# The memory values of a hybrid decoder layer: from mixed memory rows to a split projection in four pieces

### Which function is being tuned?

```
def memory_cross_attention(h_n, mem_n, w_q, w_kv, g_q, g_k, w_o):
    q = split_heads(h_n @ w_q, MEM_HEADS, MEM_HEAD_DIM)
    kv = mem_n @ w_kv
    k = split_heads(kv[..., :D_MEM_ATTN], MEM_HEADS, MEM_HEAD_DIM)
    v = split_heads(kv[..., D_MEM_ATTN:], MEM_HEADS, MEM_HEAD_DIM)
    q = rmsnorm(q, g_q)
    k = rmsnorm(k, g_k)
    sc = jnp.einsum('bhsd,bhmd->bhsm', q, k).astype(jnp.float32) * (MEM_HEAD_DIM ** -0.5)
    p = jax.nn.softmax(sc, axis=-1)
    o = jnp.einsum('bhsm,bhmd->bhsd', p, v.astype(jnp.float32)).astype(h_n.dtype)
    return merge_heads(o) @ w_o
...
        h_n = rmsnorm(h, norm_mem_g[l])
        mem_n = rmsnorm(mem, norm_memtok_g[l])
        h = h + memory_cross_attention(h_n, mem_n, w_q_mem[l], w_kv_mem[l], qnorm_g_mem[l],
                                       knorm_g_mem[l], w_o_mem[l])
```

### What was edited?

V_MEM becomes a split unit like K_MEM. Its halves move in `ORDER` (one ahead of Q_MEM, one behind it), both subtractions go to VectorE, and the projection of the 256 memory rows is made in four pieces (half by tile) at four places of TensorE's program. K_MEM and V_MEM are taken into the room of the raw memory rows. The mixing, the gain, the own projection, one taking and one turn go; eight matmuls of the values by the probabilities take their place, and their output is what O_MEM needs, already turned. `keep_warm(3, 3)` is added ahead of them.

```
-ORDER += [(u, a) for u in (Q_MEM, V_MEM, O_MEM, PEER0, PEER1, PEER2, PEER3) for a in range(2)]
+ORDER += [(V_MEM, 0), (Q_MEM, 0), (Q_MEM, 1), (V_MEM, 1)]
+ORDER += [(u, a) for u in (O_MEM, PEER0, PEER1, PEER2, PEER3) for a in range(2)]
...
-SPLIT = [n for n, (u, _) in enumerate(ORDER) if u in (K_B, K_A, V_B, V_A, K_MEM)]
-DVE_LO = [PLACE[half] for half in ((K_B, 1), (K_A, 0), (V_A, 0), (V_A, 1))]
+SPLIT = [n for n, (u, _) in enumerate(ORDER) if u in (K_B, K_A, V_B, V_A, K_MEM, V_MEM)]
+DVE_LO = [PLACE[half] for half in ((K_B, 1), (K_A, 0), (V_A, 0), (V_A, 1), (V_MEM, 0), (V_MEM, 1))]
...
-        k_mem = sb("k_mem", [P, NT, 512])
-        m_mixed = normed[:, :, 2 * P:6 * P].rearrange("p a (k n) -> p a k n", k=4)
+        k_mem, v_mem = (mem_rows[:, t, :].rearrange("p (s n) -> p s n", s=NT) for t in range(NT))
...
             for u in (OUT0, OUT1):
                 project_own(u, 0, BANK_OF[u], True, True)
+            pe.wait_ge(taken[K_MEM], 1)
+            project_rows(V_MEM, 0, 6, (m_hi, m_lo), (0,))
             turn_sums(1, (taken[OUT0], taken[OUT1]))
+            project_rows(V_MEM, 0, 6, (m_hi, m_lo), (1,))
...
             turn_part(parts_sb[:, 0, :], 2).then_inc(mq_turned, 1)
+            project_rows(V_MEM, 1, 6, (m_hi, m_lo), (0,)).then_inc(v_mem_begun, 1)
             pe.wait_ge(mk_ready, 1)
             pe.wait_ge(mq_ready, 1)
...
             ins.then_inc(m_scores, 1)
+            project_rows(V_MEM, 1, 6, (m_hi, m_lo), (1,))
             pe.wait_ge(m_probs, 1)
...
             ins.then_inc(m_probs_turned, 1)
+            keep_warm(3, 3)
+            pe.wait_ge(taken[V_MEM], NT)
             pe.wait_ge(m_probs_t, 1)
-            for k in range(KD):
+            for c in range(MH):
                 for s in range(NT):
-                    ins = pe.matmul(ps[:, 6 + k // 4, (k % 4) * P:][:, 0:P], mem_rows[:, s, k * P:(k + 1) * P],
-                                    mprobs_t[:, s, :], start=(s == 0), stop=(s == 1))
-                if k % 4 == 3:
-                    ins.then_inc(m_mix_turned, 1)
-            for a in range(2):
-                n = PLACE[V_MEM, a]
-                pe.wait_ge(m_mix_ready, a + 1)
-                pe.wait_ge(w_loaded[n % WSLOTS], 16 * (n // WSLOTS + 1))
-                for k in range(4):
-                    for c in range(MH):
-                        ins = pe.matmul(ps[c * OWN:(c + 1) * OWN, 1, 0:P], m_mixed[:, a, k, c * OWN:(c + 1) * OWN],
-                                        raw_of(n)[:, k, c * P:(c + 1) * P],
-                                        start=(a == 0 and k == 0), stop=(a == 1 and k == 3))
-                ins.then_inc(w_used, 1)
-            pe.wait_ge(taken[V_MEM], 1)
-            turn_part(parts_sb[:, 1, :], 0).then_inc(m_out, 1)
+                    ins = pe.matmul(ps[:, 1, c * OWN:(c + 1) * OWN], v_mem[:, s, c * P:(c + 1) * P],
+                                    mprobs_t[:, s, c * OWN:(c + 1) * OWN], start=(s == 0), stop=(s == 1))
+            ins.then_inc(m_out, 1)
...
             take_rows(K_MEM, k_mem, 6, 2)
+            weights_hi(V_MEM, 0)
             act.wait_ge(o_summed, 2)
...
             root_of_sums(44, NT * MH, P, MHD)
+            weights_hi(V_MEM, 1)
             act.wait_ge(o_summed, 3)
...
+            act.wait_ge(v_mem_begun, 1)
+            act.activation(v_mem[:, 0, :], bank(6), ACT.Copy, scale=root_of[:, 2:3]).then_inc(taken[V_MEM], 1)
             act.wait_ge(m_max, 1)
...
             act.wait_ge(w_used, w_done(V_MEM))
-            act.activation(parts_sb[:, 1, :], ps[:, 1, 0:P], ACT.Copy).then_inc(taken[V_MEM], 1)
+            act.activation(v_mem[:, 1, :], bank(7), ACT.Copy, scale=root_of[:, 3:4]).then_inc(taken[V_MEM], 1)
...
             join_squares(4 * OWN, 4)
+            weights_lo(PLACE[V_MEM, 0])
             group_scale(2, 13, 2)
...
             newton(14, 1, P, h_scaled)
+            weights_lo(PLACE[V_MEM, 1])
             dve.wait_ge(mk_turned, 1)
...
-            for s in range(NT):
-                ins = dve.tensor_scalar(mprobs_t[:, s, :], ps[:, 5, s * P:(s + 1) * P], root_of[:, 2 + s:3 + s], None, ALU.mult)
-            ins.then_inc(m_probs_t, 1)
-            for a in range(2):
-                dve.wait_ge(m_mix_turned, a + 1)
-                dve.tensor_tensor(m_mixed[:, a], ps[:, 6 + a, :].rearrange("p (k n) -> p k n", k=4),
-                                  mem_gain[:, 4 * a:4 * a + 4].unsqueeze(2).broadcast_to([P, 4, P]),
-                                  ALU.mult).then_inc(m_mix_ready, 1)
+            dve.tensor_copy(mprobs_t[:].rearrange("p s t -> p (s t)"), ps[:, 5, 0:SEQ]).then_inc(m_probs_t, 1)
```

More of the change, by code:

```diff
@@ L273, in hybrid_layer @@
         h_turned_ready, mem_added = sem("h_turned_ready"), sem("mem_added")
-        m_added, m_mix_turned, m_mix_ready = sem("m_added"), sem("m_mix_turned"), sem("m_mix_ready")
+        m_added = sem("m_added")
         later_ready, b_soft_hi, b_soft_lo = sem("later_ready"), sem("b_soft_hi"), sem("b_soft_lo")
-        squares_joined, h_squared, h_loaded, h_scaled, turned_ready = sem("squares_joined"), sem("h_squared"), sem("h_loaded"), sem("h_scaled"), sem("turned_ready")
+        squares_joined, v_mem_begun, h_squared, h_loaded, h_scaled, turned_ready = sem("squares_joined"), sem("v_mem_begun"), sem("h_squared"), sem("h_loaded"), sem("h_scaled"), sem("turned_ready")
         sums_ready, roots_ready = sem("sums_ready"), sem("roots_ready")
@@ L937, in _ @@
             act.wait_ge(w_used, w_done(V_MEM))
-            act.activation(parts_sb[:, 1, :], ps[:, 1, 0:P], ACT.Copy).then_inc(taken[V_MEM], 1)
+            act.activation(v_mem[:, 1, :], bank(7), ACT.Copy, scale=root_of[:, 3:4]).then_inc(taken[V_MEM], 1)
             act.wait_ge(m_out, 1)
-            act.activation(own_mem[:], ps[:, 0, 0:MH * OWN].rearrange("p (c t) -> p c t", c=MH),
+            act.activation(own_mem[:], ps[:, 1, 0:MH * OWN].rearrange("p (c t) -> p c t", c=MH),
                            ACT.Copy).then_inc(m_out_ready, 1)
```

### Where does the old version spend its time?

One profiled execution on the slowest core, in us unless ns is written; L12 is line 12 of the kernel. 1 busy time (PEld: TensorE's weight loads), 2 busy tenths in 40 slices (PEclk: granted clock), 3 DMA queues, 4 the chain that ended last, 5 costly groups with the idle time before them and its releaser, 6 DMA issues.

```text
span 254.7 us, 3642 instructions; the slowest of 8 cores (249.4 to 254.7 us)
## 1 busy us (share of the span) xinstructions
PE 188.0 (74%) x1398; PEld 116.8 (46%) x1398; DVE 133.8 (53%) x439; ACT 66.9 (26%) x153; POOL 73.3 (29%) x57
## 2 busy tenths in 40 slices
PE   6389699988939999566995811860995919394995
PEld 5389678967736888445874610110221202020221
DVE  0498630359983530772223868898744444434532
ACT  4653673890190623121011242202000000000000
POOL 2170073470006250000000423423344344434520
PEclk9959979999977999977998895595699997978699
DMA  6999999999910883999799599999999999999950
GB/s 154 317 318 344 336 336 348 340 340 314 344 82 3 252 274 133 288 310 337 273 296 315 185 270 304 359 322 337 338 331 342 323 340 350 325 338 324 326 170 21
DMA packets 10897, 72.33 MB, mean 284 GB/s; under 512 B 1248, under 2 KB 1376, under 8 KB 2816
## 3 DMA queue, kind: packets, MB, share of 16 engines
q1 hardware_dynamic: 5984, 38.54, 46.2%
q0 software_dynamic: 4896, 33.56, 39.7%
HBM read 71.96 MB, written 0.13 MB: 283 GB/s over the span
## 4 chain that ended last, share of the span: by engine, by line
PE 38%; DMA 27%; DVE 21%; ACT 8%; issue 5%; SPq 0%; POOLq 0%; DVEq 0%; ACTq 0%
DMA room<-uv_rows,expert_i 24%; PE ps L464 13%; PE ps L752 10%; PE ps L496 4%; PE ps L484 3%; ACT w_hi L804 3%; DMA gain<-cols 3%; DVE room L1379 3%; DVE ring_lo L1033 3%; PE ps L673 2%; DVE junk L1325 1%; DVE x_lo L1039 1%; ACT m_hi L809 1%; PE ps L699 1%; PE ps L683 1%
## 5 line engine op out<-in xcount | busy, mean ns | idle before, releaser
L752 PE MATMUL ps<-room,k_memt 128*32 128x512 f32 x128 | 66.3, 681 | 32.0 <-DVE k_memt L1389 32.0
L1379 DVE SCALAR_TENSOR_TENSOR room<-room,mem_rows 128x1024 f32<-128x1024 f32 x32 | 38.6, 1223 | 32.7 <-DMA room<-uv_rows,expert_i 32.3
L752 PEld LDWEIGHTS ps<-room,k_memt 128*32 128x32 f32 x128 | 15.2, 123 | 82.6 <-issue 45.6
L436 POOL DMA_INDIRECT room<-uv_rows,expert_i x30 | 35.8, 1195 | 57.2 <-DMA room<-uv_rows,expert_i 45.4
L415 POOL TENSOR_TENSOR ring_lo<-room,w_hi 128x2048 fp32r<-128x2048 f32 x6 | 27.8, 4633 | 53.7 <-ACT w_hi L804 50.4
L464 PE MATMUL ps<-w_hi,x_hi 128*128 128x512 f32 x48 | 21.1, 440 | 5.4 <-DVE ring_lo L1033 5.4
L496 PE MATMUL ps<-room,turned 128*32 128x128 f32 x576 | 20.1, 291 | 3.4 <-DVE turned L1233 2.6
L984 ACT ACTIVATE acts<-dots 128x4 f32<-128x4 f32 (+1 forms) x9 | 1.8, 205 | 74.4 <-DVE room L1379 74.4
L464 PE MATMUL ps<-ring_lo,x_hi 128*128 128x512 f32 x48 | 20.4, 425 | 0.0
L464 PE MATMUL ps<-w_hi,x_lo 128*128 128x512 f32 x48 | 20.0, 417 | 0.0
L496 PEld LDWEIGHTS ps<-room,turned 128*32 128x32 f32 x576 | 16.9, 117 | 5.8 <-DVE turned L1233 2.8
(11 more groups left out here) (208 smaller groups left out, 265.5 us busy)
## 6 DMA issues: line engine op xcount, KB each, us to landing
room<-weights SPq DMA_DIRECT2D x32, 1024.0 KB, 14.3
x_rows<-x SPq DMA_DIRECT2D x2, 512.0 KB, 5.3
mem_rows<-mem SPq DMA_DIRECT2D x1, 1024.0 KB, 25.3
stage<-keys SPq DMA_DIRECT2D x1, 1024.0 KB, 6.8
const<-consts SPq DMA_DIRECT2D x1, 619.0 KB, 20.2
gain_row<-ffn_gain_row SPq DMA_DIRECT2D x1, 512.0 KB, 16.2
room<-uv_rows,expert_i POOLq DMA_INDIRECT x30, 8.7
x_rows<-x SPq DMA_DIRECT2D x3, 128.0 KB, 14.5
```

The costliest lines, as they stand in the source:

```text
L436: pool.indirect_dma_start(out=place, out_offset=None, in_=uv_rows, in_offset=bass.IndirectOffsetOnAxis(ap=expert_i[:, j // TOPK, j % TOPK: ...
L752: ins = pe.matmul(ps[0:OWN, 5 + i, :], spread[:, j, :], gathered[j % GSLOTS][:, D + i * 512:][:, 0:512], start=(j == 0), stop=(j == COLS - 1))
L1379: dve.scalar_tensor_tensor(row, row, 1.0, x_rep, ALU.mult, ALU.mult, accum_out=dots[:, j:j + 1]).then_inc(dots_done, 1)
```

### How fast was the old version?

| | |
|---|---|
| median of 3 runs | 256.52 us (255.62 to 256.53) |
| the profiled execution | 256.53 us |
| its span on core 4, the slowest | 254.7 us (cores: 249.4 to 254.7) |
| PE, PEld busy | 188.0 us (74%), 116.8 us (46%) |
| DVE, ACT, POOL busy | 133.8 us (53%), 66.9 us (26%), 73.3 us (29%) |
| DMA | 72.33 MB, mean 284 GB/s |
| the chain that ended last | PE 38%, DMA 27%, DVE 21%, ACT 8%, issue 5% |

### Did it help?

The edit saved 1.0% of the run time.

The kernel before took 256.52 us in the median, the changed one 253.54 us (253.3 to 254.29 in four runs). The medians are 3.0 us or 1.2% apart. The ratio is 0.990, with a 95% interval of 0.986 to 0.994, so the change is faster by 1.0%, between 0.6% and 1.4%; that is small, but clear of no change. The profiled execution took 253.46 us. The median lies at the lower edge of the range that was forecast (253.5 to 258.2) and outside the range of the case that was called likeliest (254.4 to 256.8); it stands near two of the rivals, 254.2 and 253.5. Forecast were 0.9 us less, measured are 3.0.

The account below looks back on a forecast made before the run. The slowest core's chain through the memory stage to the first gather was taken as the bound. Stage 0.0, clock +1.4, key-score hole -2.8 and PEER0 refill +0.5 gave -0.9: 255.6 us, range 253.5 to 258.2.

Parts of the forecast that it names:

- the case that was called likeliest: Whole kernel: clock falls for part of V_MEM's third piece, key-score gap leaves; 255.6 us, 254.4 to 256.8, chance 0.35.
- the weight stream is done sooner: Rival: PEER2's loads start within the memory stage, freeing the queue for refills and first gathers; another 0.7, 253.5 us, chance 0.15.
- The stage at full clock: Memory stage, K_MEM's taking to O_MEM's start: 6.5 us removed and 6.5 added, plus 0.0.
- The clock: V_MEM's third piece: seven matmuls at 1.2 GHz, 0.2 us more each, plus 1.4 us, ends 0 and 2.4.
- the new stretch: TensorE from 113.2 to 116.7 us, ahead of V_MEM's third piece: 1.4 us of work, nearly all turns.
- the thin stretch of before: TensorE in the old kernel, 112.1 to 117.4 us: 1.07 us of work, then clock 0.50 from 117.8 to 121.2.
- The hole in the key scores: TensorE's 2.76 us issue gap at the scores' fourth record moves 27 records on, off the path: minus 2.8 us.
- The refill met in PEER0: TensorE in PEER0 may wait for instructions that come late behind PEER2's earlier loads: plus 0.5 us, ends 0 and 2.76.
- The end behind the first gather: Gathers and sums to the kernel's end: a shift of the first gather shifts the end by as much.
- the clock holds: Rival: V_MEM's third piece stays at full clock, as its matmuls are dense; -2.3, 254.2 us, chance 0.25.

Follow-up runs that it names:

- e4: Changed kernel with ScalarE's copy of V_MEM's first half moved ahead of the wait for the output gains; ratio 0.972 to the kernel before.
- e8: Changed kernel without the 24 matmuls of V_MEM's first half, one small matmul in their place; no ratio, K_MEM's taking to O_MEM 26.37 us.
- e2: Changed kernel with 14 small matmuls (28 records) added ahead of V_MEM's first piece; no ratio, one execution took 260.45 us.
- e3: Changed kernel with 7 small matmuls (14 records) added ahead of V_MEM's first piece; ratio 0.978 to the kernel before.
- e5: Kernel before with 51 idle one-column matmuls (102 records) in two waits of the memory stage; no ratio, O_MEM to key scores' end 8.50 us.
- e6: Kernel before with the loads of PEER2 and PEER3 held back until the first key scores are there; ratio 1.029 to the kernel before.
- e1: The changed kernel again, unaltered, as yardstick of its chip; ratio 0.991 to the kernel before.
- e7: Changed kernel with PEER2's first load waiting for V_MEM's last piece, as late as before the change; ratio 0.996 to the kernel before.
- e9: The changed kernel once more, unaltered, as yardstick of another chip; ratio 0.990 to the kernel before.
- e10: Kernel before with 51 idle one-column matmuls (102 records) in two memory-stage waits, repeated on another chip; ratio 0.995 to the kernel before.

### Why was the prediction right or wrong?

The median lies inside the stated range by 0.04 us, at its lower edge, and that is luck in part: the stretch behind the first gather, which the sum put at nothing, came out 0.9 shorter. The gap's removal was right in cause and near in size. The likeliest case missed by 2.1 us, as it held a fall of the clock that did not come. The lower edge of the range came from the rival "the weight stream is done sooner", which no run bears out.

- **The stage at full clock, forecast +0.0:** +0.15 in the median of the cores, +0.24 on the slowest. The single places: the subtraction of half one at 103.13 (forecast 103.2), K's second square sum until 109.23, piece 3 at 116.38 (116.7), the scores at 119.43 (119.45), the turns at 122.96 (122.8), the eight value matmuls 1.88 us (1.7, between 1.2 and 2.7), O_MEM at 126.49 (126.15). The value matmuls were taken 0.2 too low. At piece 3 two misses cancel: it began 0.3 sooner and took 3.06 us where 2.75 was taken.
- **The clock, forecast +1.4: this is the step that failed.** Twelve matmuls of piece 3 took 3.06 us on the chain, and piece 4 2.96, all at a granted clock of 1.00; the term is 0. "I place the new stretch between" the two rows, I wrote, and took seven matmuls at half speed. The row I leaned on has 1.07 us of work in 5.3; the new stretch has 2.69 in 4.10, with one wait of 1.48 us ahead of the piece. The new stretch was the busier of the two, and the clock held. The runs add two rows on the same side, piece 3 at full clock behind waits of 1.47 us (e4) and 1.23 us (e8), and one on the other, half clock at Q_MEM behind 2.36 (e8). Behind the thin stretch of before the clock was at 0.50 as well, so the rows at hand pointed both ways; what decides between them is not shown. The Trainium skill ("TensorE: Matmul & The Clock Gate", Part 4) made the fall likelier, as the turns of K would not count; the clock did not fall, but no run has matmuls in the place of these turns, so the rule itself was not tested, only its use here.
- **The hole in the key scores, forecast -2.8:** -2.4 in the median of the cores, -2.63 between the two slowest. The gap moved by the 27 records that were counted, and e2, e3, e5 and e6 show the mechanism: a place fixed in the stream, to about one record, and loads that keep the queues full when TensorE gets there. The Trainium skill ("Runtime: NRT & Kernel Launch", Instruction fetch mechanics) has such crossings mostly hidden. If the gap is such a crossing, the trace of e6, with the weight queue at 10.3%, agrees; with the queue full it does not, as the gap of 0.7 to 3.2 us stood on all eight cores before, and of 1.2 to 2.4 in e2.
- **The refill met in PEER0, forecast +0.5 (0 to 2.76):** 0 on six cores of the profile after, 0.20 on core 5 and 0.27 on core 0, its slowest (128 records in 3.99 us, where 3.70 is the least); up to 1.11 in e1. The term exists, its place is 127 records ahead of the other, and I took it about 0.2 too high for the core that counts.
- **The end behind the first gather, forecast 0:** -0.9 in the median of the cores, -1.03 between the two slowest. This is what brought the time below the rival "the clock holds". The rival "the weight stream is done sooner" had priced 0.7 for it. e7 does not bear it out, and over the kernels other than e6 this stretch spreads from 111 to 119 us. I leave open whether it is an effect of the change at all; the experiments' own medians (116.3 in e1, 112.7 in e9, both the changed kernel) differ by more.

With the clock's term at 0 the working gives 0.0 + 0.0 - 2.8 + 0.5 = -2.3, the rival "the clock holds" at 254.2; the median came 0.7 below it. That rival had a chance of 0.25, less than the case with the fall. What stays open is why the clock held through 112.2 to 116.3 in terms of what the engine did, beyond the rows above, and how much of the 3.0 us the last stretch really gives. That the pieces would be worth little by themselves was in the sum (+0.0), and e10 agrees for the two stages: there the change gained through the count of its instructions.

### What carries over to other kernels?

When a gap with no releaser stands at the same record on every core, count records, not microseconds: work out how far an edit moves it and whether it then lies where someone waits; a few idle matmuls in a wait can move it as well as a rewrite can, but only if that wait is long enough (14 idle matmuls on the path cost 1.0 us). Before judging a rewrite by its total, run the kernel before with the same shift; otherwise the shift's gain is put down to the rewrite. And for a guess about the clock, compare the new stretch with rows at either level, and give the nearer one the larger chance instead of taking the middle.

### What did the runs show of the hardware?

- The places of the gap recur every 127 records in this part of the stream (127 in e1 on core 2, 381 in e10 on cores 5 and 7), and the same place cost 0.7 us on one core and 3.2 on another in one execution (cores 3 and 0 before), with a DMA share of 1.02 and 1.00 around it. What sets the size is not shown.
- Idle matmuls are not free just because they stand beside a wait: the 14 of e2 (28 records) made the stage 1.0 us longer, the 7 of e3 nothing that shows (26.34).
- A small wait can hide in a wait: in e5 the gap of 0.36 us stands between the scores and the turns of the memory stage, where TensorE waits 1.12 us more anyway.
- One program can run a stage at different clocks on two cores of one execution: in e5 the granted clock was 0.80 and 0.82 on core 0 in the stretches from 112 to 121 us and 0.50 on core 1 from 108 to 120, the mixing took 5.46 and 6.78 us, and the stage 26.2 and 28.9.
